# Strassen products of a feed-forward layer: two token halves in one matmul, and a weight sum moved from VectorE to an accumulating transfer

## The chip, the cores and the metric

The kernel runs on one core of a Trainium2 chip. The metric is the device time of one execution in microseconds. The span of a profile runs from the first to the last instruction; the execution's own time is a little longer.

## What is computed

The reference is one layer of a bidirectional encoder on 512 tokens of width 1024:

```python
x = x + 0.5 * swiglu(rmsnorm(x, ffn1_norm), w_gate1, w_up1, w_down1)
h = rmsnorm(x, mix_norm); p = h @ w_in              # attention and Hyena branches
x = x + concatenate([att_out, hy_out]) @ w_out
x = x + 0.5 * swiglu(rmsnorm(x, ffn2_norm), w_gate2, w_up2, w_down2)
return rmsnorm(x, final_norm)

def swiglu(x, w_gate, w_up, w_down):
    return (jax.nn.silu(x @ w_gate) * (x @ w_up)) @ w_down   # inner width 2816
```

Everything is float32 in and out. The change touches only `x @ w_gate` and `x @ w_up` of the two feed-forward layers, and two small waits of the middle part.

## The kernel before, in words

**Split precision.** Each float32 operand is split into a high part in float32r (ScalarE copies it) and a low part (VectorE subtracts the high part). A product of the two operands is three matmuls: high weights by high tokens, high weights by low tokens, low weights by high tokens, all into one PSUM bank.

**Strassen groups.** The inner width is 22 blocks of 128 columns. The first 6 of layer 1 and the first 4 of layer 2 are computed plainly. The others go in pairs `i`, and each pair is done once for the gate (`b = 0`) and once for the up weights (`b = 1`). Call one such (i, b) a group: there are 16 in layer 1 and 18 in layer 2. A group does seven products (a Winograd form of Strassen's scheme) instead of eight. A product (`product`, L2184) contracts 512 rows, so it is 4 steps of 3 matmuls, each 128x128 weights by 256 tokens. A group is thus 84 matmuls. The tokens of the seven products, `xt_hi` and `xt_lo`, were combined once ahead of the loop. The weights are combined anew in each group, in four parts:

- part a: the upper block of the pair as it is loaded, for products 1 and 2 (`raw[2b]`, to `wt_hi`/`wt_lo` places 0 and 1);
- part c: `sums_23[b]`, for products 6 and 7; half of it is a load with an accumulating transfer on top, half a VectorE add (`more_sums`, L1501);
- part d: `raw[2b+1]`, for products 5 and 4; its first half is a load with an accumulating transfer on top;
- part e: `sums_4[b]`, for product 3, the "fourth sum": VectorE adds half of `sums_23[b]` and half of `raw[2b]` (`more_sums`, L1503).

ScalarE makes the high parts (`high_a`, `high_c`, `high_d`, `high_e`), VectorE the low ones (`low_a` to `low_e`), and each low part counts up `part_split`. `sums_23`, `sums_4` and the four `raw` buffers are double buffered by `b`.

**Order on TensorE.** Group k runs products 6, 7, 5, 4, then 1 and 2 of group k+1 (`begin`), then 3 of group k, and so on. Products 6, 1 and 3 are chained in one bank; ScalarE keeps copies on the way (`keep_1`, `keep_2`, `keep_7`), and product 5 waits for `keep_2`, product 4 for `keep_7`. VectorE joins bank and kept copy (`upper_near`, `lower_far`, `lower_near`).

**Queues.** All orders are written out by hand, and each engine works its queue in order. ScalarE's queue in a group is `high_e(k)`, `keep_2(k)`, `high_a(k+1)`, `keep_7(k)`, `high_c(k+1)`, `high_d(k+1)`, `keep_1(k+1)`, then `high_e(k+1)`. SyncE's queue for a group (`group`, L438) is: the load of part a (512 KB, waits for `more_sums` of group k-2), the base of `sums_23` (256 KB, waits for `low_c` of group k-2), the two bases of part d (256 KB each, wait for `low_d` of group k-2). GpSimd's queue (`sums`, L584) waits until the three bases of group k have landed and issues two accumulating transfers from DRAM of 256 KB each. The first group of each layer has waits of its own.

Of the kernel before, what the change touches and what calls it, by code (L numbers as in the profile page):

```python
# [14 lines left out]
P = 128  # L15
# [88 lines left out]
def build(nc, a, out):  # L104
    ctx = ExitStack()
    with ctx:
# [60 lines left out]
        xt_f = [place(f"xt_f{n}", [P, 7, 4, HALF], at=t_at[n])[0] for n in range(2)]  # L167
        xt_lo = [place(f"xt_lo{n}", [P, 7, 4, HALF], F32R, at=t_at[n])[0] for n in range(2)]
        xt_hi = [place(f"xt_hi{n}", [P, 7, 4, HALF], F32R, at=t_at[n] + t_size // 2)[0] for n in range(2)]
        h_f = [place(f"h_f{n}", [P, NF, S], at=h_at[n])[0] for n in range(2)]  # L170
# [110 lines left out]
        x_landed = [sem(f"x_landed{k}") for k in range(KD)]  # L281
        ident_landed, cols_landed, mlp_landed, lam_landed, dft_landed, late_landed, filt_landed = (
            sem(n) for n in ("ident_landed", "cols_landed", "mlp_landed", "lam_landed",
                             "dft_landed", "late_landed", "filt_landed"))
# [18 lines left out]
        lam_dot, lam_exp = sem("lam_dot"), sem("lam_exp")  # L303
        w4_set, filt_sum, filt_read, filt_set = sem("w4_set"), sem("filt_sum"), sem("filt_read"), sem("filt_set")

# [25 lines left out]

        a_landed, base_landed, sums_landed = ([sem(f"{n}{b}") for b in range(2)] for n in ("a_landed", "base_landed", "sums_landed"))
        part_hi, part_split, more_made, s_used = sem("part_hi"), sem("part_split"), sem("more_made"), sem("s_used")
        t_made, t_hi_made, t_split = sem("t_made"), sem("t_hi_made"), sem("t_split")
        kept, joined, gated, hidden = sem("kept"), sem("joined"), sem("gated"), sem("hidden")

# [18 lines left out]

        def more(ffn, b, i, which):

            return turns(2, ffn, b, i, which // 2)

# [26 lines left out]
        def first_half(n):  # L386

            return bank[n][:, 0:HALF]

        def col(name, k=0):  # L390
# [21 lines left out]
        def _(sp):  # L412
# [8 lines left out]
            def others():  # L421

                sp.dma_start(z_t[:], a["c_z"]).then_inc(mlp_landed, 16)
                sp.dma_start(lam_in[:].rearrange("p k d -> p (k d)"), a["lambdas"].to_broadcast([P, 4 * DK])).then_inc(lam_landed, 16)
                sp.dma_start(rel[:], a["rel_bias"]).then_inc(late_landed, 16)
# [69 lines left out]
            def down(wd, n_first):  # L495
                w = wd.rearrange("d p k c -> (d p) k c")
                ffn = 0 if n_first == N_DOWN1 else 1
                for i in range(2):
                    for j in range(4):
                        for c, (k0, kb) in enumerate(CHUNKS):  # L500
                            n = 12 * i + 3 * j + c
                            if n < RAW:
                                if n % 2 == 0:
                                    sp.wait_ge(more_made, more(ffn, n // 2, PAIRS - 1, 4))
# [51 lines left out]
        def _(pool):  # L556
# [9 lines left out]
            def squares(s):  # L566
# [54 lines left out]
        def _(act):  # L621
# [53 lines left out]
            def mlp_highs():  # L675
                act.wait_ge(s_used, 7 * G0[1])
                act.wait_ge(mlp_landed, 16)
# [74 lines left out]
            def high_c(ffn, b, i, used_std=None):  # L752
                act.wait_ge(more_made, more(ffn, b, i, 2))
# [35 lines left out]
            def keep_7(ffn, b, i):  # L789
                act.wait_ge(s_used, used(ffn, b, i, 1))  # L790
                wait(act, joined, joins(ffn, b - 1, i, "far"))
                nc.scalar.copy(chain_7[:], first_half(CHAIN_BANKS[b][2])).then_inc(kept, 1)

# [409 lines left out]
        def _(dve):  # L1203
# [318 lines left out]
            def lower_near(ffn, b, i):  # L1522
# [3 lines left out]
                dst = up_b[:, 0:HALF] if b else silu[:, 1, 0:HALF]  # L1526
                nc.vector.tensor_tensor(dst, first_half(CHAIN_BANKS[b][2]), chain_2[:], ALU.subtract).then_inc(joined, 1)

# [79 lines left out]
            def vectors():  # L1608
                for k in range(2):
                    dve.wait_ge(vec_sum, k + 1)  # L1610
                    nc.vector.tensor_scalar(vec[:, k * S:(k + 1) * S], bank[k][0:HEADS, :], DK ** 0.5, None,
                                            ALU.mult).then_inc(vec_set, 1)
                dve.wait_ge(lam_landed, 16)
                for k in range(2):
# [88 lines left out]
            def filters(t):  # L1703
# [7 lines left out]
                else:  # L1711
                    nc.vector.tensor_tensor(hsum[:, 0, :], total, decay[:, 0, :], ALU.mult).then_inc(filt_read, 1)
                    dve.wait_ge(filt_read, 1)
                    first = hsum[0:1, 0, :]
# [427 lines left out]
        def _(pe):  # L2142
# [49 lines left out]
            def product(ffn, which, b, start=False):  # L2192

                m = M_OF[which]
                high, low = operand(POS[which])
                dst = first_half(CHAIN_BANKS[b][{2: 1, 7: 2, 4: 2}.get(which, 0)])
                for k in range(4):
                    nc.tensor.matmul(dst, high[:, k, :], xt_hi[ffn][:, m, k, :], start=start and k == 0, stop=False, skip_group_check=True)  # L2198
                    nc.tensor.matmul(dst, high[:, k, :], xt_lo[ffn][:, m, k, :], start=False, stop=False, skip_group_check=True)  # L2199
                    ins = nc.tensor.matmul(dst, low[:, k, :], xt_hi[ffn][:, m, k, :], start=False, stop=which in (2, 3, 4) and k == 3,  # L2200
                                           skip_group_check=True)
# [654 lines left out]
```

## Time and profile before

| | |
|---|---|
| time, median of 3 runs | 969.24 us (969.03 to 969.33) |
| the profiled execution's own time | 969.0 us |
| its span | 967.2 us |
| TensorE busy | 960.2 us, 99% |
| VectorE busy | 664.1 us, 69% |
| ScalarE busy | 440.0 us, 45% |
| moved by DMA | 128.69 MB |

Most views give busy time per engine, or the idle time before an instruction with what ended it. The two layers' Strassen groups lie between about 73 and 234 us and between about 656 and 838 us of the span.

### The profile page before, as it was taken

Reading aid. Unit: us, or ns where it says so; the run is one execution under the profiler, and the core shown is the slowest. Engines: PE = TensorE matmul, PEld = TensorE weight load, DVE = VectorE, ACT = ScalarE, POOL = GpSimd, SP = SyncE. Lnnn points to the kernel's source line nnn. Section 1 sums busy time; section 2 is a strip of 40 time slices with the busy share of each in tenths; the row PEclk is TensorE's granted clock in tenths of the full one; section 3 lists DMA queues with packets and bytes.
Section 4 is the critical chain, followed back from the end, with each engine's and each line's share of the span. In section 5 each row is a group of like instructions: output and inputs, shape, how many; then the busy total and the mean of one; then the engine's idle time right before and its main releaser. Section 6 shows DMA issues by size and latency. Waiting matters only on the chain.

```text
span 967.2 us, 15550 instructions
## 1 busy us (share of the span) xinstructions
PE 960.2 (99%) x5755; PEld 839.7 (87%) x5755; DVE 664.1 (69%) x999; ACT 440.0 (45%) x699; POOL 88.1 (9%) x104
## 2 busy tenths in 40 slices
PE   9999999999999999999999999999999999999998
PEld 7889999999888887677777878889999999988887
DVE  6887886777754438868898755788787677743333
ACT  6445665546333233234454563446565554622222
POOL 0011121210011010000000000011111121000100
PEclk9999999999999999999999999999999999999999
DMA  7356777674433346121221332246777767333322
GB/s 233 136 144 171 197 175 192 167 192 139 138 98 100 98 127 238 66 86 48 82 85 44 124 106 91 99 137 159 188 187 182 190 171 183 99 104 99 89 70 87
DMA packets 55031, 128.69 MB, mean 133 GB/s; under 512 B 5955, under 2 KB 14288, under 8 KB 54725
## 3 DMA queue, kind: packets, MB, share of 16 engines
q1 hardware_dynamic: 44452, 107.31, 34.2%
q0 software_dynamic: 10384, 20.67, 12.3%
q8 instruction: 31, 0.51, 0.2%
q14 instruction: 20, 0.16, 0.1%
q10 hardware_dynamic: 144, 0.05, 0.1%
HBM read 123.78 MB, written 4.22 MB: 132 GB/s over the span
## 4 chain that ended last, share of the span: by engine, by line
PE 94%; DVE 3%; issue 1%; ACT 1%; DMA 0%; DVEq 0%; SPq 0%; ACTq 0%
PE bank L2151 14%; PE bank L2153 14%; PE bank L2152 14%; PE bank L2198 12%; PE bank L2199 12%; PE bank L2200 12%; PE bank L2639 1%; PE bank L2640 1%; PE bank L2641 1%; PE bank L2531 1%; PE bank L2285 1%; PE bank L2286 1%; PE bank L2287 1%; ACT prob L960 0%; PE bank L2365 0%
## 5 line engine op out<-in xcount | busy, mean ns | idle before, releaser
L1216 DVE TENSOR_TENSOR w_lo<-raw,w_hi 128x1024 fp32r<-128x1024 f32 (+1 forms) x94 | 113.3, 1205 | 110.2 <-ACT w_hi L630 109.9
L630 ACT CAST w_hi<-raw 128x1024 fp32r<-128x1024 f32 (+1 forms) x94 | 95.0, 1011 | 187.5 <-PE bank L2153 172.4
L2198 PE MATMUL bank<-xt_hi,w_hi 128*128 128x256 f32 x544 | 154.2, 284 | 0.0
L2199 PE MATMUL bank<-xt_lo,w_hi 128*128 128x256 f32 x544 | 153.9, 283 | 0.0
L2200 PE MATMUL bank<-xt_hi,w_lo 128*128 128x256 f32 x544 | 153.9, 283 | 0.0
L2151 PE MATMUL bank<-x_hi,w_hi 128*128 128x512 f32 x320 | 128.5, 402 | 0.1
L2152 PE MATMUL bank<-h_lo,w_hi 128*128 128x512 f32 x330 | 128.4, 389 | 0.0
L2153 PE MATMUL bank<-x_hi,w_lo 128*128 128x512 f32 x320 | 124.8, 390 | 0.0
L2152 PE MATMUL bank<-x_lo,w_hi 128*128 128x512 f32 x320 | 124.7, 390 | 0.0
L2199 PE MATMUL bank<-xt_lo,wt_hi 128*128 128x256 f32 x408 | 115.5, 283 | 0.0
L2200 PE MATMUL bank<-xt_hi,wt_lo 128*128 128x256 f32 x408 | 115.5, 283 | 0.0
L2198 PE MATMUL bank<-xt_hi,wt_hi 128*128 128x256 f32 x408 | 115.5, 283 | 0.0
L2198 PEld LDWEIGHTS bank<-xt_hi,w_hi 128*128 128x128 f32 x544 | 104.4, 192 | 0.4 <-issue 0.3
L2199 PEld LDWEIGHTS bank<-xt_lo,w_hi 128*128 128x128 f32 x544 | 104.4, 192 | 0.0
L2200 PEld LDWEIGHTS bank<-xt_hi,w_lo 128*128 128x128 f32 x544 | 104.4, 192 | 0.0
L2199 PEld LDWEIGHTS bank<-xt_lo,wt_hi 128*128 128x128 f32 x408 | 78.3, 192 | 0.1
L2198 PEld LDWEIGHTS bank<-xt_hi,wt_hi 128*128 128x128 f32 x408 | 78.3, 192 | 0.1
L2200 PEld LDWEIGHTS bank<-xt_hi,wt_lo 128*128 128x128 f32 x408 | 78.3, 192 | 0.0
L2151 PEld LDWEIGHTS bank<-x_hi,w_hi 128*128 128x128 f32 x320 | 60.1, 188 | 17.1 <-issue 5.6
L2152 PEld LDWEIGHTS bank<-h_lo,w_hi 128*128 128x128 f32 x330 | 62.0, 188 | 12.8
L2153 PEld LDWEIGHTS bank<-x_hi,w_lo 128*128 128x128 f32 x320 | 60.1, 188 | 12.8
L2152 PEld LDWEIGHTS bank<-x_lo,w_hi 128*128 128x128 f32 x320 | 60.2, 188 | 12.3 <-issue 0.7
(370 smaller groups left out, 1856.5 us busy)
## 6 DMA issues: line engine op xcount, KB each, us to landing
raw<-in_ffn_w_down SPq DMA_DIRECT2D x32, 512.0 KB, 3.5
raw<-in_ffn_w_gate SPq DMA_DIRECT2D x25, 512.0 KB, 4.4
raw<-in_ffn_w_up SPq DMA_DIRECT2D x25, 512.0 KB, 4.5
raw<-in_w_in SPq DMA_DIRECT2D x24, 512.0 KB, 3.3
raw<-in_ffn_w_gate SPq DMA_DIRECT2D x34, 256.0 KB, 3.2
raw<-in_ffn_w_up SPq DMA_DIRECT2D x34, 256.0 KB, 3.1
raw<-in_ffn_w_down SPq DMA_DIRECT2D x16, 384.0 KB, 3.1
sums<-in_ffn_w_gate SPq DMA_DIRECT2D x17, 256.0 KB, 3.9
```

The source lines that it names most:

```text
L630: nc.scalar.copy(w_hi[:, half, 0:kb, :], raw[:, slot, 0:kb, :]).then_inc(w_hi_made, 1)
L1216: nc.vector.tensor_tensor(w_lo[:, half, 0:kb, :], raw[:, slot, 0:kb, :], w_hi[:, half, 0:kb, :].bitcast(F32), ALU.subtract).then_inc(w_spl ...
L2151: nc.tensor.matmul(dst, w_hi[:, half, k, :], hi, start=first and k == 0, stop=False)
L2152: nc.tensor.matmul(dst, w_hi[:, half, k, :], lo, start=False, stop=False)
L2153: ins = nc.tensor.matmul(dst, w_lo[:, half, k, :], hi, start=False, stop=last and k == kb - 1)
L2198: nc.tensor.matmul(dst, high[:, k, :], xt_hi[ffn][:, m, k, :], start=start and k == 0, stop=False, skip_group_check=True)
L2199: nc.tensor.matmul(dst, high[:, k, :], xt_lo[ffn][:, m, k, :], start=False, stop=False, skip_group_check=True)
L2200: ins = nc.tensor.matmul(dst, low[:, k, :], xt_hi[ffn][:, m, k, :], start=False, stop=which in (2, 3, 4) and k == 3, skip_group_check=True)
L2285: nc.tensor.matmul(dst, hi[:, k, :], h_ops[1][f][0][:, tokens], start=f == 0, stop=False)
L2286: nc.tensor.matmul(dst, hi[:, k, :], h_ops[1][f][1][:, tokens], start=False, stop=False)
L2287: ins = nc.tensor.matmul(dst, lo[:, k, :], h_ops[1][f][0][:, tokens], start=False, stop=f == NF - 1)
L2531: ins = nc.tensor.matmul(bank[6][:], v_nat[:, kt, :], attn_t[:, kt, :], start=kt == 0, stop=kt == NT - 1)
```

## The change

1. **Products 2 and 4.** The low and high tokens now lie in one tensor, `xt_both` (part 0 low, part 1 high). High weights by low tokens and high weights by high tokens become one matmul of 512 columns over a whole PSUM bank, the low result in the first half and the high one in the second; low weights by high tokens is a second matmul of 256 columns into the second half. Product 7, which shares its bank with product 4, goes to the second half too. VectorE then needs two adds instead of one in `upper_near` and `lower_near`.
2. **The fourth sum.** VectorE's add (L1503) is gone. SyncE loads a second copy of half of the upper block into `sums_4[b]` (256 KB), and GpSimd issues an accumulating transfer of `sums_23[b, 0:4]` onto it, from SBUF to SBUF. `high_e` waits for that transfer. `base_landed` now counts four landings.
3. **Small things.** Two semaphores are merged or dropped (`lam_landed`, `filt_read`), outside the groups.

```diff
             def group(ffn, n_first, w, b, i):
...
-                    sp.wait_ge(more_made, more(ffn, b - 2, i, 4))
+                    sp.wait_ge(more_made, more(ffn, b - 2, i))
                 sp.dma_start(raw[:, 2 * b, :, :], upper).then_inc(a_landed[b], 16)
+                if first:
+                    if ffn:
+                        sp.wait_ge(part_split, 4 * G0[1])
+                else:
+                    sp.wait_ge(part_split, fourths(ffn, b - 2, i, "e"))
+                sp.dma_start(sums_4[:, b], upper[:, 4:8, :]).then_inc(base_landed[b], 16)
                 if first:
                     wait(sp, w_used, n_first)
                 else:
...
+            def fours(ffn, b, i):
+
+                pool.wait_ge(more_made, more(ffn, b, i))
+                pool.dma_start(sums_4[:, b], sums_23[:, b, 0:4, :], accum_op=ALU.add).then_inc(four_landed[b], 16)
+
             def sums(ffn, wg, wu):
 
                 for i in range(I0[ffn], PAIRS):
                     for b, w in enumerate((wg, wu)):
-                        pool.wait_ge(base_landed[b], landings(ffn, i, 3))
+                        pool.wait_ge(base_landed[b], landings(ffn, i, 4))
                         pool.dma_start(sums_23[:, b, 4:8, :], w[2 * i][:, 0:4, :], accum_op=ALU.add).then_inc(sums_landed[b], 16)
                         pool.dma_start(raw[:, 2 * b + 1, 0:4, :], w[2 * i + 1][:, 4:8, :], accum_op=ALU.add).then_inc(sums_landed[b], 16)
+                        if b or i > I0[ffn]:
+                            fours(ffn, 1 - b, i if b else i - 1)
+                fours(ffn, 1, PAIRS - 1)
...
             def high_e(ffn, b, i):
-                act.wait_ge(more_made, more(ffn, b, i, 4))
+                act.wait_ge(four_landed[b], landings(ffn, i, 1))
...
                 nc.vector.tensor_tensor(sums_23[:, b, 0:4, :], raw[:, 2 * b + 1, 0:4, :], raw[:, 2 * b, 0:4, :], ALU.add).then_inc(more_made, 1)
-                dve.wait_ge(more_made, more(ffn, b, i, 2))
-                nc.vector.tensor_tensor(sums_4[:, b], sums_23[:, b, 0:4, :], raw[:, 2 * b, 4:8, :], ALU.add).then_inc(more_made, 1)
...
                 dst = up_a1[:] if b else silu[:, 0, 0:HALF]
-                nc.vector.tensor_tensor(dst, first_half(CHAIN_BANKS[b][1]), chain_1[:], ALU.add).then_inc(joined, 1)
+                nc.vector.tensor_tensor(dst, second_half(CHAIN_BANKS[b][1]), chain_1[:], ALU.add).then_inc(near_begun, 1)
+                dve.wait_ge(near_begun, turns(2, ffn, b, i, 1))
+                nc.vector.tensor_tensor(dst, first_half(CHAIN_BANKS[b][1]), dst, ALU.add).then_inc(joined, 1)
...
-                dst = first_half(CHAIN_BANKS[b][{2: 1, 7: 2, 4: 2}.get(which, 0)])
+                n = CHAIN_BANKS[b][{2: 1, 7: 2, 4: 2}.get(which, 0)]
+                if which in (2, 4):
+                    for k in range(4):
+                        nc.tensor.matmul(bank[n][:], high[:, k, :], xt_both[ffn][:, :, m, k, :], start=start and k == 0, stop=False,
+                                         skip_group_check=True)
+                        ins = nc.tensor.matmul(second_half(n), low[:, k, :], xt_hi[ffn][:, m, k, :], start=False, stop=k == 3,
+                                               skip_group_check=True)
+                    ins.then_inc(s_used, 1)
+                    return
+                dst = second_half(n) if which == 7 else first_half(n)
```

`lower_near` gets the same two adds as `upper_near`, with a subtraction of `chain_2` first. `keep_7` reads the second half of its bank.

## Rows read from the trace of the kernel before

**Rows 1.** The page: span, and busy time of each engine.

```profile
span 967.2 us, 15550 instructions
...
PE 960.2 (99%) x5755; PEld 839.7 (87%) x5755; DVE 664.1 (69%) x999; ACT 440.0 (45%) x699; POOL 88.1 (9%) x104
```

**Rows 2.** Windows: length, PE, PEld, DVE, ACT, POOL busy, clock, DMA share, GB/s.

```profile
100.00:150.00 50.00, 50.00 (x419) 50.00 (x418) 40.06 (x60) 30.70 (x52) 8.80 (x10) 1.00 0.74 185
...
250.00:300.00 50.00, 50.00 (x221) 41.32 (x221) 27.51 (x38) 15.55 (x20) 6.30 (x6) 1.00 0.31 94
```

**Rows 3.** Timeline of TensorE in a Strassen group: start, length, line.

```profile
120.02 0.28 PE L2198 MATMUL bank<-xt_hi,w_hi 128*128 128x256 f32 x1
120.14 0.28 PE L2199 MATMUL bank<-xt_lo,w_hi 128*128 128x256 f32 x1
```

**Rows 4.** Timeline of TensorE in the down projection of layer 1.

```profile
300.13 0.39 PE L2151 MATMUL bank<-h_hi_e,w_hi 128*128 128x512 f32 x1
300.36 0.39 PE L2152 MATMUL bank<-h_lo,w_hi 128*128 128x512 f32 x1
```

**Rows 5.** Timeline of GpSimd, groups of layer 1.

```profile
69.37 1.22 POOL L590 DMA_DIRECT2D raw<-in_ffn_w_up  x1
...
201.70 0.87 POOL L589 DMA_DIRECT2D sums<-in_ffn_w_gate  x1 [8.39 <-DMA raw<-in_ffn_w_gate]
202.24 1.22 POOL L590 DMA_DIRECT2D raw<-in_ffn_w_gate  x1
```

**Rows 6.** Timeline of SyncE's queue, the last two base loads of a group.

```profile
197.51 0.33 SPq L457 DMA_DIRECT2D raw<-in_ffn_w_gate  x1
198.04 0.33 SPq L458 DMA_DIRECT2D raw<-in_ffn_w_gate  x1
```

**Rows 7.** DMA issues of those two, each its own window: us to landing.

```profile
raw<-in_ffn_w_gate SPq DMA_DIRECT2D x1, 256.0 KB, 2.9
...
raw<-in_ffn_w_gate SPq DMA_DIRECT2D x1, 256.0 KB, 3.4
```

**Rows 8.** DMA issues from GpSimd at 79.70/80.24, 69.37 and 192.09: us to landing.

```profile
sums<-in_ffn_w_gate POOLq DMA_DIRECT2D x1, 256.0 KB, 3.7
raw<-in_ffn_w_gate POOLq DMA_DIRECT2D x1, 256.0 KB, 5.1
...
raw<-in_ffn_w_up POOLq DMA_DIRECT2D x1, 256.0 KB, 6.7
...
raw<-in_ffn_w_up POOLq DMA_DIRECT2D x1, 256.0 KB, 7.5
```

**Rows 9.** Timeline of ScalarE: `high_e` and `high_a`, with idle time before.

```profile
197.26 0.62 ACT L773 CAST wt_hi<-sums 128x512 fp32r<-128x512 f32 x1 [2.43 <-PE bank L2200]
...
199.05 1.05 ACT L750 CAST wt_hi<-raw 128x1024 fp32r<-128x1024 f32 x1
```

**Rows 10.** Timeline of VectorE: `low_d`, then `low_a` and `more_sums`.

```profile
196.27 1.22 DVE L1492 TENSOR_TENSOR w_lo<-raw,w_hi 128x1024 fp32r<-128x1024 f32 x1
...
200.13 1.23 DVE L1483 TENSOR_TENSOR wt_lo<-raw,wt_hi 128x1024 fp32r<-128x1024 f32 x1 [1.19 <-ACT wt_hi L750]
201.27 0.68 DVE L1501 TENSOR_TENSOR sums<-raw 128x512 f32<-128x512 f32 x1
```

**Rows 11.** Timeline of VectorE: `low_e` of groups 0, 14 (layer 1), 0, 16 (layer 2).

```profile
76.35 0.68 DVE L1496 TENSOR_TENSOR wt_lo<-sums,wt_hi 128x512 fp32r<-128x512 f32 x1
...
218.13 0.69 DVE L1496 TENSOR_TENSOR wt_lo<-sums,wt_hi 128x512 fp32r<-128x512 f32 x1 [0.49 <-ACT wt_hi L773]
...
662.00 0.69 DVE L1496 TENSOR_TENSOR wt_lo<-sums,wt_hi 128x512 fp32r<-128x512 f32 x1
...
821.64 0.69 DVE L1496 TENSOR_TENSOR wt_lo<-sums,wt_hi 128x512 fp32r<-128x512 f32 x1 [0.49 <-ACT wt_hi L773]
```

**Rows 12.** Timeline of ScalarE: `keep_2` of group 14 (layer 1) and 16 (layer 2).

```profile
218.86 0.37 ACT L787 COPY chain<-bank 128x256 f32<-128x256 f32 x1 [0.76 <-PE bank L2200]
...
822.37 0.37 ACT L787 COPY chain<-bank 128x256 f32<-128x256 f32 x1 [0.76 <-PE bank L2200]
```

More of the change, by code:

```diff
@@ L167, in build @@
         xt_f = [place(f"xt_f{n}", [P, 7, 4, HALF], at=t_at[n])[0] for n in range(2)]
-        xt_lo = [place(f"xt_lo{n}", [P, 7, 4, HALF], F32R, at=t_at[n])[0] for n in range(2)]
-        xt_hi = [place(f"xt_hi{n}", [P, 7, 4, HALF], F32R, at=t_at[n] + t_size // 2)[0] for n in range(2)]
+        xt_both = [place(f"xt_both{n}", [P, 2, 7, 4, HALF], F32R, at=t_at[n])[0] for n in range(2)]
+        xt_lo, xt_hi = ([x[:, part] for x in xt_both] for part in range(2))
         h_f = [place(f"h_f{n}", [P, NF, S], at=h_at[n])[0] for n in range(2)]
@@ L281, in build @@
         x_landed = [sem(f"x_landed{k}") for k in range(KD)]
-        ident_landed, cols_landed, mlp_landed, lam_landed, dft_landed, late_landed, filt_landed = (
-            sem(n) for n in ("ident_landed", "cols_landed", "mlp_landed", "lam_landed",
+        ident_landed, cols_landed, mlp_landed, dft_landed, late_landed, filt_landed = (
+            sem(n) for n in ("ident_landed", "cols_landed", "mlp_landed",
                              "dft_landed", "late_landed", "filt_landed"))
@@ L303, in build @@
         lam_dot, lam_exp = sem("lam_dot"), sem("lam_exp")
-        w4_set, filt_sum, filt_read, filt_set = sem("w4_set"), sem("filt_sum"), sem("filt_read"), sem("filt_set")
+        w4_set, filt_sum, filt_set = sem("w4_set"), sem("filt_sum"), sem("filt_set")
         resid_moved = sem("resid_moved")
@@ L330, in build @@
             sem(n) for n in ("fin_set", "fin_turned", "out_turned", "out_even", "out_odd"))
-        a_landed, base_landed, sums_landed = ([sem(f"{n}{b}") for b in range(2)] for n in ("a_landed", "base_landed", "sums_landed"))
+        a_landed, base_landed, sums_landed, four_landed = ([sem(f"{n}{b}") for b in range(2)] for n in ("a_landed", "base_landed", "sums_landed", "four_landed"))
         part_hi, part_split, more_made, s_used = sem("part_hi"), sem("part_split"), sem("more_made"), sem("s_used")
         t_made, t_hi_made, t_split = sem("t_made"), sem("t_hi_made"), sem("t_split")
-        kept, joined, gated, hidden = sem("kept"), sem("joined"), sem("gated"), sem("hidden")
+        kept, near_begun, joined, gated, hidden = sem("kept"), sem("near_begun"), sem("joined"), sem("gated"), sem("hidden")
         dve_chain = sem("dve_chain")
@@ L354, in fourths, with more @@
             return turns(4, ffn, b, i, "acde".index(which) + 1)
-        def more(ffn, b, i, which):
-            return turns(2, ffn, b, i, which // 2)
+        def more(ffn, b, i):
+            return turns(1, ffn, b, i, 1)
         def held(ffn, b, i, which):
@@ L388, in first_half, with second_half @@
             return bank[n][:, 0:HALF]
+        def second_half(n):
+            return bank[n][:, HALF:]
         def col(name, k=0):
@@ L423, in others @@
                 sp.dma_start(z_t[:], a["c_z"]).then_inc(mlp_landed, 16)
-                sp.dma_start(lam_in[:].rearrange("p k d -> p (k d)"), a["lambdas"].to_broadcast([P, 4 * DK])).then_inc(lam_landed, 16)
+                sp.dma_start(lam_in[:].rearrange("p k d -> p (k d)"), a["lambdas"].to_broadcast([P, 4 * DK])).then_inc(mlp_landed, 16)
                 sp.dma_start(rel[:], a["rel_bias"]).then_inc(late_landed, 16)
@@ L503, in down @@
                                 if n % 2 == 0:
-                                    sp.wait_ge(more_made, more(ffn, n // 2, PAIRS - 1, 4))
+                                    sp.wait_ge(more_made, more(ffn, n // 2, PAIRS - 1))
                                 else:
@@ L676, in mlp_highs @@
                 act.wait_ge(s_used, 7 * G0[1])
-                act.wait_ge(mlp_landed, 16)
+                act.wait_ge(mlp_landed, 32)
                 act.wait_ge(pool_moved, 16)
@@ L752, in high_c @@
             def high_c(ffn, b, i, used_std=None):
-                act.wait_ge(more_made, more(ffn, b, i, 2))
+                act.wait_ge(more_made, more(ffn, b, i))
                 act.wait_ge(sums_landed[b], landings(ffn, i, 2))
@@ L791, in keep_7 @@
                 wait(act, joined, joins(ffn, b - 1, i, "far"))
-                nc.scalar.copy(chain_7[:], first_half(CHAIN_BANKS[b][2])).then_inc(kept, 1)
+                nc.scalar.copy(chain_7[:], second_half(CHAIN_BANKS[b][2])).then_inc(kept, 1)
             def gate_a1(ffn, i):
@@ L1526, in lower_near @@
                 dst = up_b[:, 0:HALF] if b else silu[:, 1, 0:HALF]
-                nc.vector.tensor_tensor(dst, first_half(CHAIN_BANKS[b][2]), chain_2[:], ALU.subtract).then_inc(joined, 1)
+                nc.vector.tensor_tensor(dst, second_half(CHAIN_BANKS[b][2]), chain_2[:], ALU.subtract).then_inc(near_begun, 1)
+                dve.wait_ge(near_begun, turns(2, ffn, b, i, 2))
+                nc.vector.tensor_tensor(dst, first_half(CHAIN_BANKS[b][2]), dst, ALU.add).then_inc(joined, 1)
             def hidden_a1(ffn, i):
@@ L1612, in vectors @@
                                             ALU.mult).then_inc(vec_set, 1)
-                dve.wait_ge(lam_landed, 16)
+                dve.wait_ge(mlp_landed, 32)
                 for k in range(2):
@@ L1711, in filters @@
                 else:
-                    nc.vector.tensor_tensor(hsum[:, 0, :], total, decay[:, 0, :], ALU.mult).then_inc(filt_read, 1)
-                    dve.wait_ge(filt_read, 1)
+                    link(nc.vector.tensor_tensor(hsum[:, 0, :], total, decay[:, 0, :], ALU.mult))
                     first = hsum[0:1, 0, :]
@@ L2199, in product @@
                     nc.tensor.matmul(dst, high[:, k, :], xt_lo[ffn][:, m, k, :], start=False, stop=False, skip_group_check=True)
-                    ins = nc.tensor.matmul(dst, low[:, k, :], xt_hi[ffn][:, m, k, :], start=False, stop=which in (2, 3, 4) and k == 3,
+                    ins = nc.tensor.matmul(dst, low[:, k, :], xt_hi[ffn][:, m, k, :], start=False, stop=which == 3 and k == 3,
                                            skip_group_check=True)
```

## The prediction, made before the result was known

> **What bounds the kernel now.** I read the page first: TensorE is busy for 960.2 of 967.2 us [rows 1], so nothing else sets the end, and an edit gains only what it takes off TensorE. The windows show that this holds within the Strassen groups: 50.00 of 50 us busy at a granted clock of 1.00, with the DMA engines at 0.74 and VectorE at 40 of 50 us [rows 2]. No spare time is left on TensorE, and everything else is hidden under it. The timeline of TensorE gives its pitch: 256-column matmuls start every 0.12 us [rows 3], 512-column ones every 0.227 us (0.23 between these two starts; 0.226 is 50 us by 221 matmuls) [rows 2, 4]. A group of 84 matmuls therefore lasts 10.08 us. The profiled execution took 969.0 us, 0.24 us under the median of the runs, and the sum is made against 969.0.
>
> **The new matmuls.** In products 2 and 4 each step loses two 256-column matmuls (0.240 us) and gets one of 512 columns (0.227 us): 0.013 us a step, 8 steps a group, 34 groups: 272 x 0.013 = 3.5 us. Bounds: if a matmul over two token halves costs no less than two, 0; if it costs only the columns, 512 x (0.227 - 0.120)/256 = 0.214 us, then 7.1 us. I take 3.5 us, since the 512-column row is the same kind of matmul. This comes off TensorE only while TensorE is the bound.
>
> **VectorE.** It loses one add of 128x512 a group, 0.68 us like the one that stays [rows 10], and gets two of 128x256, each between half of that and all of it: 0 to +0.7 us a group, on an engine that idles 10 of 50 us [rows 2]. `low_d` moves later by one such add; it ends at 197.49 [rows 10], and TensorE uses it at product 5, two products of 1.44 us after product 3 before it ended, thus at 200.1 at the latest (`high_e` had waited for that end until 197.26 [rows 9]). The 2.6 us cover it, so I cost it at nothing; if the cover were gone, up to 0.7 x 34 = 24 us. The merged semaphores cost nothing: no wait of the middle part gets a later producer.
>
> **The fourth sum, the step that matters.** Two waits are new, and they close a ring across four engines:
>
> 1. SyncE loads the base of `sums_4[b]` for group k+1 only after `low_e(k-1)`, and this load stands ahead of the bases of `sums_23` and of part d in its queue. Before, these waited for `low_c` and `low_d`. All four base loads, and the next part-a load behind them, now start after `low_e(k-1)`.
> 2. GpSimd waits for all four landings of group k+1, issues its two accumulating transfers, and only then issues the fourth sum of group k.
> 3. `high_e(k)` on ScalarE waits for that fourth sum, and `low_e(k)` follows it.
>
> So `low_e(k)` comes one trip around the ring after `low_e(k-1)`. Before, `low_e` needed only VectorE's own add. The trip, from the end of one `low_e` to the end of the next:
>
> - `low_e(k-1)` ends, SyncE issues: 0.1 us (after `low_d` ended at 197.49 it issued at 197.51 [rows 6, 10]).
> - Four base loads, issued some 0.5 us apart [rows 6]. The two last ones landed 2.9 and 3.4 us after issue [rows 7], thus 0.95 us apart. Lower bound: three gaps of 0.5 plus 3.0 = 4.5 us. Upper bound: 2.9 + 3 x 0.95 = 5.8 us, since a fourth 256 KB is in the same queue. I take 4.7, near the lower bound: the 0.95 was measured with an accumulating transfer still on its way (issued at 192.09, landed 7.5 us later [rows 8]), and the ring has none at this point.
> - Landing to GpSimd's issue: 198.04 + 3.4 = 201.4 to 201.70 [rows 5, 7], 0.3 us.
> - Three accumulating transfers. The first lands 3.7 us after issue; a second, issued 0.54 us later, 5.1 us after its own issue, so 1.9 us after the first [rows 5, 8]. With a 512 KB load moving between them the second takes 6.7 to 7.5 us [rows 8]. The third comes from SBUF, which no row shows. If it moves like the others and one behind the other: 3.7 + 2 x 1.9 = 7.5 us. Lower bound, if it moves beside them: issued 1.1 us after the first, 3.7 to land, 4.8 us. Upper bound, with a load between: 9.0 us. I take 7.5, because the pair that nothing disturbed shows one behind the other.
> - Landing to `high_e`, 0.1; `high_e` 0.62 [rows 9]; `low_e` 0.69 [rows 11]: 1.4 us.
>
> Sum: 0.1 + 4.7 + 0.3 + 7.5 + 1.4 = **14.0 us** (bounds 11.1 and 16.6), against the 10.08 us that TensorE needs. The ring becomes the bound. The other conditions of the fourth sum come earlier: `more_sums(k)` is done about 2.7 us after `low_e(k-1)` (0.4 for `keep_2`, `high_a` 1.05, `low_a` 1.2, the add 0.7, less the 0.7 of `low_e` that runs beside [rows 9, 10, 12]), and the 512 KB load of part a, issued just after, moves in the gap between the bases' landing and GpSimd's first bytes.
>
> The Trainium skill ("DMA: Bandwidth & Descriptors", section on the anatomy of one DMA on the GpSimd path) fits such a transfer at 2.0 us plus its bytes by 436 GB/s, 2.6 us for 256 KB. The accumulating ones here take 3.7 us. By the page three in a row would be 3.8 us and the ring 10.3 us, an estimate that would leave the time near 975 us.
>
> **What is late next.** ScalarE's queue is in order, and behind `high_e(k)` stands `keep_2(k)`, for which product 5 waits, then `high_a(k+1)`. So TensorE stops ahead of product 5 of each group, after products 6 and 7.
>
> **The sum.** Layer 1: the fourth sum of group 0 goes out behind the two transfers of group 1. The second was issued at 69.37 [rows 5] and landed 6.7 us later [rows 8], at 76.1; plus 1.9 is 78.0, plus 1.4 is 79.4 for the end of `low_e(0)` (77.0 before [rows 11]). Then 14 trips up to group 14; group 15 has no base loads behind it. 79.4 + 14 x 14.0 = 275.4. `high_e(14)` ends 0.7 earlier, `keep_2` takes 0.37 [rows 12], and product 5 begins at 275.1. Before, product 6 ended at 218.7 (`keep_2` waited for it until 218.86 [rows 12]) and product 5 began one product later, at 220.1. Delay: 55.0 us. Layer 2: `low_e(0)` ends at 662.7 as before [rows 11] (its transfers are out early). 16 trips: 886.7, product 5 of group 16 at 886.4 against 823.7 (822.2 plus 1.44, by the same reading). Delay: 62.7 us. Together 117.7 us. In the two or three groups of each layer that the ring does not hold, the new matmuls give back some 0.3 us. 969.0 + 117.7 - 0.3 = **1086 us**. In general: 1086 + 30 x (trip - 14.0). The 3.5 us are otherwise lost in TensorE's idle time.
>
> **Rivals.**
>
> *The third transfer overlaps* (trip 11.1 to 12.4 us, time 999 to 1038 us). For it: its source is SBUF. Against: the undisturbed pair lands 1.9 us apart though issued 0.54 apart [rows 8]. Chance 0.15.
>
> *A load gets between, or the clock falls* (trip above 15.6 us, time 1134 to 1164 us and over). If the part-a load moves among the accumulating transfers, each such meeting costs 1.6 to 2.4 us (6.7 or 7.5 against 5.1 [rows 8]). TensorE would also idle some 3.7 us in each group, which it never did before at clock 1.00 [rows 2]; if the clock then fell to its half, the five products from 5 to 3 (60 matmuls, 7.2 us) would take up to 14.4 us, and with `keep_2` 0.4 and `high_e` 0.6 ahead and behind the trip would be 15.4 us, or 1128 us. The ring hides a shorter fall. The Trainium skill ("TensorE: Matmul & The Clock Gate", section on HAM oscillation) tells of a loop whose every wait for a transfer lowered the clock again. Chance 0.15.
>
> *The ring stays hidden* (not slower). If a trip is 10.09 us or less (where 1086 + 30 x (trip - 14) meets 969), TensorE stays the bound and keeps its 3.5 us: 965.5 us. One thing would do it: an SBUF-to-SBUF transfer landing in about 2.7 us or less, beside the others, with the bases at their lower bound (11.1 less 1.0). For it: the lower bounds sum to only 1.0 us above TensorE's need. Against: it needs every term at its least. Chance 0.06 for faster, 0.02 for no change.
>
> **Chances and range.** My forecast, a trip of 12.4 to 15.6 us (1038 to 1134 us), 0.62; the others as above. The bounds of the trip give 999 to 1164 us. For 8 in 10 I take 1003 to 1160: this leaves out the hidden ring, the fastest part of the overlap, and the far end. Faster or slower means by over 0.2% (1.9 us), about what a measurement of this kernel can tell: faster 0.06, same 0.02, slower 0.92.
>
> **What the profile after would show.** GpSimd with three issues a group, 14.0 us from one triple to the next in both layers. The longest waits: ScalarE at `high_e` for a DMA into `sums`, and TensorE idle 3 to 4 us ahead of product 5. SyncE's wait at the new load released by `low_e`. TensorE's share near 88%, matmuls of 512 columns in the groups at 0.227 us. Base loads landing about 4.8 us after `low_e`, the fourth sum about 7.5 us after GpSimd's first issue; if the trip is off, one of these two is the term that was mis-sized. I am wrong in kind if TensorE is at 99% in the groups, or waits there for something else than `keep_2`.

## The result

The changed kernel takes 1117.89 us (median, 1115.55 to 1124.53) against 969.13 us: ratio 1.1548, 95% interval 1.1524 to 1.1571. It is slower by 15%, as forecast in kind; the forecast was 1086 us and the range 1003 to 1160 us. The execution in the profile below took 1124.5 us, the longest of the four, so what is read from it belongs to 1124.5 us and not to the median. The chain that ended last had been 94% TensorE. The page of the changed kernel, with its span, its busy times and this chain:

```profile
span 1122.7 us, 15183 instructions
...
PE 1012.0 (90%) x5483; PEld 869.8 (77%) x5483; DVE 671.2 (60%) x1033; ACT 434.0 (39%) x699; POOL 118.4 (11%) x138
...
PE 52%; DMA 30%; DVE 5%; issue 4%; SPq 3%; POOL 3%; ACT 3%; ACTq 0%; DVEq 0%; POOLq 0%
```

TensorE went from 99% to 90% busy [rows 1], and 30% of the chain is now transfers. The windows of the changed kernel, two in the groups of layer 1 and then a short one from 183.5 to 187.0 us (columns as in [rows 2]):

```profile
100.00:150.00 50.00, 40.91 (x266) 38.33 (x266) 28.25 (x43) 19.14 (x34) 10.62 (x12) 0.86 0.62 153
150.00:200.00 50.00, 39.22 (x250) 36.74 (x249) 26.56 (x42) 18.25 (x32) 7.96 (x9) 0.86 0.65 153
...
183.50:187.00 3.50, 2.79 (x13) 2.79 (x14) 2.56 (x4) 1.87 (x5) 0.00 (x0) 0.50 0.44 134
```

In 50 us there were 419 matmuls before [rows 2] and 266 and 250 now; a group now has 76 matmuls, eight of them wide, where it had 84, so at the old pace some 380 would fit. Every other engine is less busy too, and so are the DMA engines (0.62 against 0.74): no engine is full, and all of them wait. The mean granted clock of TensorE is 0.86, and in the short window it is at half, the 1.2 GHz level.

Who waited for whom from 100 to 240 us, changed kernel, total, times and longest:

```profile
POOL sums L604 <- DMA raw<-in_ffn_w_up: 61.9, 5, 13.1
POOL sums L604 <- DMA raw<-in_ffn_w_gate: 61.6, 5, 12.8
ACT wt_hi L791 <- DMA sums<-sums: 58.1, 9, 8.5
...
PE bank L2226 <- ACT chain L805: 28.3, 9, 5.4
```

and the same for SyncE's queue:

```profile
SPq L457 <- DVE wt_lo L1514: 105.9, 9, 14.3
```

These are the ring's links: GpSimd waits for the base loads, `high_e` (L791) for the fourth sum, SyncE's new load (L457) for `low_e` (L1514), and TensorE stops behind `keep_2` (L805), once a group.

One trip of the ring, from the timelines of VectorE, SyncE, GpSimd and ScalarE, in order of time. `low_e(k-1)`, the four base loads and the next part-a load:

```profile
183.64 0.69 DVE L1514 TENSOR_TENSOR wt_lo<-sums,wt_hi 128x512 fp32r<-128x512 f32 x1 [4.94 <-ACT wt_hi L791]
...
184.36 0.33 SPq L457 DMA_DIRECT2D sums<-in_ffn_w_up  x1
184.91 0.33 SPq L462 DMA_DIRECT2D sums<-in_ffn_w_up  x1
185.54 0.33 SPq L467 DMA_DIRECT2D raw<-in_ffn_w_up  x1
185.99 0.36 SPq L468 DMA_DIRECT2D raw<-in_ffn_w_up  x1
187.16 0.33 SPq L451 DMA_DIRECT2D raw<-in_ffn_w_gate  x1
```

GpSimd's three transfers, then `high_e(k)` and `low_e(k)`:

```profile
190.57 0.87 POOL L604 DMA_DIRECT2D sums<-in_ffn_w_up  x1 [12.17 <-DMA raw<-in_ffn_w_up]
191.11 1.22 POOL L605 DMA_DIRECT2D raw<-in_ffn_w_up  x1
191.65 1.58 POOL L597 DMA_DIRECT2D sums<-sums  x1
...
197.80 0.62 ACT L791 CAST wt_hi<-sums 128x512 fp32r<-128x512 f32 x1 [5.86 <-DMA sums<-sums]
...
198.45 0.69 DVE L1514 TENSOR_TENSOR wt_lo<-sums,wt_hi 128x512 fp32r<-128x512 f32 x1 [3.43 <-ACT wt_hi L791]
```

From `low_e` at 183.64 to `low_e` at 198.45 are 14.8 us. The DMA view gives the landings in us from issue: first the base loads at 184.36 and 185.99 (first and fourth), then GpSimd's three:

```profile
sums<-in_ffn_w_up SPq DMA_DIRECT2D x1, 256.0 KB, 2.6
...
raw<-in_ffn_w_up SPq DMA_DIRECT2D x1, 256.0 KB, 4.3
...
sums<-in_ffn_w_up POOLq DMA_DIRECT2D x1, 256.0 KB, 3.7
raw<-in_ffn_w_up POOLq DMA_DIRECT2D x1, 256.0 KB, 5.3
sums<-sums POOLq DMA_DIRECT2D x1, 256.0 KB, 6.1
```

The bases are in at 190.3, 6.0 us after `low_e` ended at 184.33. The three transfers land at 194.3, 196.4 and 197.75. `low_e` of the groups that the prediction used (timeline of VectorE; groups 0 and 14 of layer 1, 0 and 16 of layer 2, against [rows 11]):

```profile
79.48 0.69 DVE L1514 TENSOR_TENSOR wt_lo<-sums,wt_hi 128x512 fp32r<-128x512 f32 x1 [2.84 <-ACT wt_hi L791]
...
289.86 0.70 DVE L1514 TENSOR_TENSOR wt_lo<-sums,wt_hi 128x512 fp32r<-128x512 f32 x1 [7.66 <-ACT wt_hi L791]
...
735.63 0.69 DVE L1514 TENSOR_TENSOR wt_lo<-sums,wt_hi 128x512 fp32r<-128x512 f32 x1 [0.39 <-ACT wt_hi L791]
...
976.41 0.69 DVE L1514 TENSOR_TENSOR wt_lo<-sums,wt_hi 128x512 fp32r<-128x512 f32 x1 [5.73 <-ACT wt_hi L791]
```

14 trips in 210.4 us and 16 in 240.8 us: 15.0 us a trip. Averaged over the 30 trips, from the landing events of the trace: from the end of `low_e` to the last base landing 5.9 us (0.1 of it to SyncE's issue), to GpSimd's issue 0.3, to the start of `high_e` 7.5 (median 7.25), to the end of the next `low_e` 1.3 us.

### The profile page after: what moved, and what is told of

Read it like the earlier page. It is cut to its first block, busy times and chain, and to the rows that moved or that the text cites. A ratio compares the mean times of both kernels' runs of the same rounds, so it can differ in the third digit from the quotient of the medians.

```text
span 1122.7 us, 15183 instructions
## 1 busy us (share of the span) xinstructions
PE 1012.0 (90%) x5483; PEld 869.8 (77%) x5483; DVE 671.2 (60%) x1033; ACT 434.0 (39%) x699; POOL 118.4 (11%) x138
## 4 chain that ended last, share of the span: by engine, by line
PE 52%; DMA 30%; DVE 5%; issue 4%; SPq 3%; POOL 3%; ACT 3%; ACTq 0%; DVEq 0%; POOLq 0%
DMA sums<-sums 18%; PE bank L2170 12%; PE bank L2172 12%; PE bank L2171 12%; DMA raw<-in_ffn_w_up 6%; DMA raw<-in_ffn_w_gate 6%; POOL sums L604 2%; DVE wt_lo L1514 2%; ACT wt_hi L791 2%; PE bank L2667 1%; PE bank L2669 1%; PE bank L2668 1%; SPq L462 1%; PE bank L2559 1%; SPq L467 1%
## 5 line engine op out<-in xcount | busy, mean ns | idle before, releaser
L2226 PE MATMUL bank<-xt_both,w_hi 128*128 128x256 f32 x408 | 130.9, 321 | 103.3 <-ACT chain L805 103.3
L2226 PEld LDWEIGHTS bank<-xt_both,w_hi 128*128 128x128 f32 x408 | 88.0, 216 | 109.8 <-ACT chain L805 88.8
L2228 PE MATMUL bank<-xt_both,w_lo 128*128 128x256 f32 x408 | 127.1, 312 | 0.0
L2227 PE MATMUL bank<-xt_both,w_hi 128*128 128x256 f32 x408 | 126.7, 311 | 0.0
L1514 DVE TENSOR_TENSOR wt_lo<-sums,wt_hi 128x512 fp32r<-128x512 f32 x34 | 23.6, 693 | 152.1 <-ACT wt_hi L791 151.9
L791 ACT CAST wt_hi<-sums 128x512 fp32r<-128x512 f32 x34 | 21.0, 618 | 211.7 <-DMA sums<-sums 208.2
L2228 PEld LDWEIGHTS bank<-xt_both,w_lo 128*128 128x128 f32 x408 | 89.4, 219 | 0.0
L2227 PEld LDWEIGHTS bank<-xt_both,w_hi 128*128 128x128 f32 x408 | 89.2, 219 | 0.0
L2226 PE MATMUL bank<-xt_both,wt_hi 128*128 128x256 f32 x272 | 77.8, 286 | 0.1
L2227 PE MATMUL bank<-xt_both,wt_hi 128*128 128x256 f32 x272 | 77.5, 285 | 0.0
L2228 PE MATMUL bank<-xt_both,wt_lo 128*128 128x256 f32 x272 | 77.4, 285 | 0.0
L2170 PE MATMUL bank<-h_hi_t,w_hi 128*128 128x512 f32 x180 | 70.0, 389 | 0.0
L2172 PE MATMUL bank<-h_hi_t,w_lo 128*128 128x512 f32 x180 | 70.0, 389 | 0.0
```

What stands on the lines that cost most here:

```text
L791: nc.scalar.copy(wt_hi[:, 2], sums_4[:, b]).then_inc(part_hi, 1)
L1514: nc.vector.tensor_tensor(wt_lo[:, 2], sums_4[:, b], wt_hi[:, 2].bitcast(F32), ALU.subtract).then_inc(part_split, 1)
L2170: nc.tensor.matmul(dst, w_hi[:, half, k, :], hi, start=first and k == 0, stop=False)
L2172: ins = nc.tensor.matmul(dst, w_lo[:, half, k, :], hi, start=False, stop=last and k == kb - 1)
```

## Experiments

All are compared with the kernel before on the same chip in the same rounds (median of before 968.86 to 969.02 us). Intervals are 95%.

**The matmuls alone.** The kernel before with item 1 of the change; the fourth sum is VectorE's again.

> The kernel before with the new matmuls alone; the fourth sum stays VectorE's add. Theory (a 512-column matmul over the two token halves takes 0.227 us like any other, and TensorE is the bound): 969.1 - 272 x 0.013 = 965.6 us, TensorE 99% busy in the groups, a group of 9.97 us. Rival A (two halves cost as two matmuls): 969 us. Rival B (the added VectorE adds come onto the path): above 969 us, up to 24 us more.

967.93 us, ratio 0.999 (0.998 to 1.0). A gain, but 0.9 us instead of 3.5; the interval reaches 1.0, but each of the ten runs (967.5 to 968.2 us) is below each of the 13 of before (968.7 to 969.3). The timeline of TensorE in this kernel shows the first cause, at 100.75 to 101.70:

```profile
100.75 0.40 PE L2206 MATMUL bank<-xt_both,w_hi 128*128 128x512 f32 x1
100.98 0.28 PE L2208 MATMUL bank<-xt_both,w_lo 128*128 128x256 f32 x1
101.10 0.40 PE L2206 MATMUL bank<-xt_both,w_hi 128*128 128x512 f32 x1
101.34 0.28 PE L2208 MATMUL bank<-xt_both,w_lo 128*128 128x256 f32 x1
```

and the second, ahead of product 6 of group 1 (once in each layer):

```profile
85.56 0.28 PE L2216 MATMUL bank<-xt_both,wt_lo 128*128 128x256 f32 x1
86.34 0.36 PE L2214 MATMUL bank<-xt_both,w_hi 128*128 128x256 f32 x1 [0.51 <-ACT chain L786]
```

From one 512-column matmul to the next start are 0.236 us on the mean over all groups, not 0.227; a group takes 10.03 us. And TensorE stands still for 0.67 us, waiting for `keep_1` (L786). The kernel before also lost 0.15 us at this place in each layer.

**The fourth sum alone.** The changed kernel with the old matmuls and single adds.

> The changed kernel with the old matmuls of products 2 and 4: the accumulating fourth sum alone. Theory (the ring over SyncE, GpSimd, ScalarE and VectorE sets the pace, TensorE's work lies inside it): the trip stays at 15.0 us and the time at 1118 us within 5 us, the 3.5 us of the matmuls not to be seen. Rival (the new matmuls or the lowered clock are part of the slowdown): the trip is shorter than 15.0 by 1 us or more, 1088 us or less.

1114.45 us, ratio 1.1504 (1.1485 to 1.1523); trip 14.8 us. The transfer of the sum, with its waits, makes the whole loss. Its median is 3.4 us below that of the full change. The two profiled executions differ by more, 1113.8 against 1124.5 us, and their trips by 0.28 us: GpSimd's first issue to `high_e` is 7.2 instead of 7.5 us, since the second transfer lands 1.9 instead of 2.3 us behind the first on the mean. Why is open, and how much of it is scatter between executions too.

**Part a later.** One wait more ahead of the 512 KB load:

```diff
                     sp.wait_ge(more_made, more(ffn, b - 2, i))
+                    sp.wait_ge(sums_landed[1 - b], landings(ffn, i if b else i - 1, 2))
                 sp.dma_start(raw[:, 2 * b, :, :], upper).then_inc(a_landed[b], 16)
```

> The changed kernel, but the 512 KB load of part a of group k+2 also waits until the accumulating transfers of group k+1 have landed, so that it no longer moves right behind the four base loads. Theory A (the base loads landed 5.9 us after low_e instead of 4.8 because that load moves among them): bases at 4.8 to 5.0 us, trip 14.0 us, about 1087 us. Theory B (four loads of 256 KB need 5.9 us by themselves): bases still at 5.9 us, trip 15.0 us, 1118 us; up to 1140 us if the load now meets the fourth sum or comes late for high_a.

1103.72 us, ratio 1.1411 (1.1367 to 1.1454); trip 14.6 us. Neither number came out. The bases moved from 5.9 to 5.8 us only, so theory A is out: the load behind them is not what makes them late. The part after GpSimd's issue shrank more, from 7.5 to 7.1 us, but this part is also 7.2 us with the fourth sum alone and 7.3 us with `keep_2` first (below), where part a is loaded as in the changed kernel. The experiment shows 14 us less in the median, but not for certain in which term.

**Three base loads.** The base of `sums_4` is loaded for the first group of each layer only, GpSimd waits for three landings, and the base of `sums_23` waits for `low_e`. In the later groups the fourth sum is then added onto old contents, so the layer's result is not that of the reference:

```diff
-                sp.dma_start(sums_4[:, b], upper[:, 4:8, :]).then_inc(base_landed[b], 16)
...
-                    sp.wait_ge(part_split, fourths(ffn, b - 2, i, "c"))
+                    sp.wait_ge(part_split, fourths(ffn, b - 2, i, "e"))
```

> The changed kernel without the base load of the fourth sum in all but the first group of each layer (the fourth sum then adds onto old contents, so the gate and up products are not those of the reference); the base of sums_23 waits for low_e in its place. Theory (the base loads move at one rate, about 1.0 us for each 256 KB after a first landing at 2.7 us): bases at 4.9 us, trip 14.0 us, 30 us less: 1088 us. Rival (issue and latency set the landing, or the 512 KB load behind): bases at 5.4 us or more, 1103 us or more.

1079.05 us, ratio 1.1142 (1.1117 to 1.1167); trip 13.7 us. The bases land 4.7 us after `low_e`, 1.2 us earlier than with four. That is about the distance between two landings, and the fourth base load is worth 39 us of the whole.

**ScalarE's order.** `keep_2(k)` ahead of `high_e(k)`:

```diff
-                high_e(ffn, 0, i)
                 keep_2(ffn, 0, i)
+                high_e(ffn, 0, i)
```

and the same for `b = 1`, behind `gate_a2`.

> The changed kernel with keep_2(k) ahead of high_e(k) in ScalarE's queue, so that product 5 does not wait behind the fourth sum. Theory (TensorE's stop at product 5 is only where the ring shows, not what makes it): trip still 14.8 to 15.0 us, 1113 to 1120 us, and TensorE's idle time moves on to product 4, behind keep_7. Rival (the order of ScalarE's queue is the cause): trip 13.5 us or less, 1075 us or less.

1117.64 us, ratio 1.1497 (1.1435 to 1.156); trip 15.0 us. The time did not move. The waits of TensorE in this kernel, 100 to 240 us, show that the stop did:

```profile
PE bank L2218 <- ACT chain L810: 25.7, 9, 3.8
```

It is 25.7 us behind `keep_7` (L810), where it was 28.3 behind `keep_2`. The place where TensorE waits is not the cause of the wait.

**GpSimd's order.** The fourth sum of a group right behind its own two transfers:

```diff
-                        if b or i > I0[ffn]:
-                            fours(ffn, 1 - b, i if b else i - 1)
-                fours(ffn, 1, PAIRS - 1)
+                        fours(ffn, b, i)
```

> The changed kernel with one thing moved in GpSimd's queue: the fourth sum of group k goes out right behind the two transfers of group k, ahead of those of group k+1. Theory (the ring ran through the wait for the bases of group k+1): the fourth sum no longer waits for those, so a trip around what is left (low_e(k), bases of group k+2, their transfers, more_sums, the fourth sum) serves two groups: 5.9 + 0.3 + 5.9 + 0.8 + 3.7 + 1.4 = 18 us for two, under 20 us; time 965 to 995 us, the upper end if the transfers of the next group wait behind this fourth sum and come late for more_sums. Rival (too much traffic in the queues): 1035 us or more.

999.5 us, ratio 1.0319 (1.0302 to 1.0336); a group takes 11.0 us. One line moved gives back 118 of 149 us. The same instructions and bytes are issued. The rest is 4.5 us above the upper end that I had given: two groups take 22 us, where I had worked out 18 to 20.

**A base load of its own.** In `group`, the load of `sums_4`, with its wait for `low_e`, goes behind the other three; GpSimd waits for three landings, and the fourth sum alone for this one:

```diff
                 sp.dma_start(raw[:, 2 * b + 1, 4:8, :], lower[:, 4:8, :]).then_inc(base_landed[b], 16)
+                if first:
+                    if ffn:
+                        sp.wait_ge(part_split, 4 * G0[1])
+                else:
+                    sp.wait_ge(part_split, fourths(ffn, b - 2, i, "e"))
+                sp.dma_start(sums_4[:, b], upper[:, 4:8, :]).then_inc(early_landed[b], 16)
...
+                pool.wait_ge(early_landed[b], 16 + landings(ffn, i, 1))
                 pool.dma_start(sums_4[:, b], sums_23[:, b, 0:4, :], accum_op=ALU.add).then_inc(four_landed[b], 16)
```

> The changed kernel, but the base load of the fourth sum comes last in its group on SyncE and only the fourth sum waits for it; the other three bases wait for low_c and low_d as before. GpSimd's order stays. Theory (it is the wait for low_e ahead of the other bases that closes the ring): TensorE is the bound again in most groups, group time 10 to 11 us, 966 to 1000 us; the upper end if the fourth sum, issued third, lands some us late for keep_2 (I work out 0 to 1 us late a group). Rival (DMA engines too full with 2.3 MB a group, whatever waits): above 1060 us.

1035.08 us, ratio 1.0693 (1.0675 to 1.0711); 12.0 us a group. Better by 83 us, but outside what either theory gave. The DMA view from 100 to 240 us says why (median us to landing):

```profile
sums<-sums POOLq DMA_DIRECT2D x12, 256.0 KB, 7.6
```

The fourth sum, still third in GpSimd's turn and now moving beside base loads, lands 7.6 us after issue instead of 6.1, and holds `high_e` and what stands behind it on ScalarE. By the timelines of ScalarE and VectorE from 151 to 161 us, the late `high_e` puts off `high_a`, this `low_a` and `more_sums`, these `high_c` and `high_d`, and these `low_c` and `low_d`, for which the next bases wait. TensorE ends no long wait on this way. Two of its links in the waits from 100 to 240 us, `high_c` behind `more_sums` and SyncE's load of part d behind `low_d`:

```profile
ACT w_hi L778 <- DVE sums L1520: 20.2, 12, 2.2
...
SPq L461 <- DVE w_lo L1511: 21.5, 12, 2.3
```

**The same with `keep_2` first.**

> The base of the fourth sum last and on its own (as before), and keep_2(k) ahead of high_e(k). With the wait for low_e off the other bases, the fourth sum landed some 10 us after GpSimd's first issue and held keep_2. Theory: it then has until product 3 of its own group, but high_a(k+1) and keep_7(k) still stand behind high_e(k), and product 4 waits for keep_7: one product (1.44 us) of the 1.9 us lost per group comes back, 34 x 1.4 = 49 us: 985 to 995 us. Rival (a ring through low_d and the queues' traffic holds the pace): 1030 us or more.

1031.52 us, ratio 1.0645 (1.0626 to 1.0664). The theory fell and the rival's number came: 3.6 us is all that ScalarE's order gave, with `high_a` still behind `high_e`. The wider ring just described holds 12.0 us a group; the next experiment shows that it goes through GpSimd's turn.

**Both cures.** The own base load and GpSimd's new order together.

> The changed kernel with both cures: the fourth sum right behind its own group's transfers on GpSimd, and its base load last and on its own. The wait for the bases of the next group and the wait for low_e ahead of the other bases are both gone. Theory A (what was left at 999.5 us with the first cure alone, a trip of 11.0 us, was the wait for low_e ahead of the bases): 966 to 975 us, trip 10.0 to 10.2 us. Theory B (it is traffic: 2.3 MB a group, DMA engines 0.88 busy at 11.0 us, which would have to be 0.97 at 10.0): 990 to 1005 us, trip 10.7 us or more.

970.71 us, ratio 1.0019 (1.001 to 1.0029). Windows of the two kernels, GpSimd's order alone first, then both cures:

```profile
100.00:150.00 50.00, 48.11 (x358) 45.46 (x357) 40.42 (x63) 27.57 (x48) 11.36 (x13) 1.00 0.89 223
```

```profile
100.00:150.00 50.00, 50.00 (x380) 47.94 (x380) 41.31 (x66) 30.37 (x53) 13.26 (x15) 1.00 0.93 238
```

Theory A holds: TensorE is busy all 50 us with the DMA engines at 0.93. The traffic of the change fits under TensorE; its waits did not. Against the matmuls alone 2.8 us are left: TensorE's late starts in the groups sum to 4.0 us here and to 1.3 us there.

**One run of columns.** The matmuls alone, the 512-column operand taken from two neighbouring blocks of the high tokens. The low tokens are then left out of products 2 and 4, and the layer's result is not that of the reference:

```diff
-xt_both[ffn][:, :, m, k, :]
+xt_hi[ffn][:, m, min(k, 2):min(k, 2) + 2, :].rearrange("p k c -> p (k c)")
```

> The new matmuls alone, with another moving operand in the 512-column matmul: two neighbouring blocks of the high tokens, one run of 512 columns, instead of a low and a high block 28 KB apart (products 2 and 4 are then not those of the reference). With the two blocks far apart, a 512-column start was followed by the next one after 0.231 to 0.242 us, 0.236 on the mean, not 0.227. Theory A (the jump within the operand costs it): 0.227 to 0.229 us, a group of 9.97 us, 1.5 to 2 us less than the 967.9 us of the new matmuls alone: 966.2 us. Theory B (the change between 512- and 256-column matmuls costs it, one of each a step): 0.236 us again, 967.9 us.

968.12 us, ratio 0.9991 (0.9982 to 1.0); the next start comes again 0.236 us after a 512-column one. The jump between the token halves costs nothing, so theory A is out.

**`gate_b` later.** The matmuls alone, and in ScalarE's queue:

```diff
-                gate_b(ffn, i)
                 high_d(ffn, 1, i)
                 keep_1(ffn, 1, i)
+                gate_b(ffn, i)
```

> The new matmuls alone, with gate_b moved behind high_d and keep_1 in ScalarE's queue. In group 1 of each layer TensorE stood still for 0.67 us (a start 0.79 us after the one before) ahead of product 6, for keep_1, which stood behind gate_b, which waits for the second of the two new VectorE adds. Theory: those two stops go, 967.9 - 1.3 = 966.6 us. Rival (the stop comes from a late base load or from VectorE's later work): 967.9 us. If it holds this is the fastest of all versions.

966.21 us, ratio 0.9973 (0.9962 to 0.9983). The two stops are gone, which is 1.3 of the 1.7 us against the matmuls alone. The 512-column starts also went from 0.236 to 0.234 us on the mean, though the matmuls are the same.

**512-column matmuls together.** The version above, with the four of 512 columns ahead of the four of 256 in products 2 and 4.

> The fastest version so far (the new matmuls alone, gate_b behind keep_1, 966.2 us), with the matmuls of products 2 and 4 in another order: the four of 512 columns first, then the four of 256, instead of one of each in turn. A step of 0.236 + 0.117 us did not change with one run of columns, so the jump in the operand is not it. Theory (the change of length between neighbours costs some 0.006 us a step): the 512-column starts go to 0.227 us and the group to 9.97 us or less, 966.2 - 1.5 = 964.7 us. Rival (a 512-column matmul in this bank and beside this traffic costs 0.236 us however placed): 966.2 us.

965.35 us, ratio 0.9963 (0.995 to 0.9977), the fastest of all. A part of the theory's step: the 512-column starts go from 0.234 to 0.232 us on the mean (0.228 to 0.236 by their place in the four), not to 0.227. Why a 512-column matmul here costs more than in the down projection [rows 4] is mostly open. The operand's layout has no share; of the 0.009 us above 0.227 the place of `gate_b` took 0.002 off and the order of the matmuls another 0.002.

## Why the prediction was right, and where a step missed

**The ring: right.** All links are in the waits above, and the bound moved to it. Three experiments show it and not only argue it: GpSimd's order alone takes 118 us off, both waits cured take all but 2 us off, and ScalarE's order, where TensorE was seen to wait, takes nothing off.

**The trip: 14.0 us forecast, 15.0 measured.** The term that was mis-sized is the four base loads: 4.7 us taken (bounds 4.5 to 5.8), 5.8 measured from SyncE's first issue (5.9 from `low_e`), the upper bound. I had argued that they would move faster with no accumulating transfer beside them. They did not: each landing comes 1.0 to 1.2 us behind the one before, 1.0 to 1.1 with part a held back too, and leaving one load out gave 1.2 us back. The load of part a does not keep to the gap where I had placed it: it lands some 7.4 us after `low_e`, behind the last base and 1.2 us after GpSimd's issue. It costs the bases 0.1 to 0.2 us. The three accumulating transfers were sized well, 7.5 us from issue to landing forecast and 7.4 measured (median 7.15), but the parts differ: second behind first 2.1 us at the median, 2.3 on the mean (1.9 taken), the one from SBUF 1.3 us behind the second (1.9 taken). The other terms held: 0.1, 0.3, 1.3 (1.4 taken). The formula 1086 + 30 x (trip - 14.0) with 15.04 gives 1117 us. That this is close to the median of 1118 is luck: the trip was read from an execution of 1124.5 us, and there the formula lacks 7 us. `low_e(0)` of layer 1 ended 0.8 us later than taken, that of layer 2 came another 0.9 us late against the end of layer 1, and 5.0 us are the price of the clock told under the rivals.

**The price of one transfer.** The first accumulating transfer of a group took 3.7 us in both kernels where nothing disturbed it. The Trainium skill's fit ("DMA: Bandwidth & Descriptors", section on the anatomy of one DMA on the GpSimd path) gives 2.6 us for 256 KB, an estimate. For these accumulating transfers the traces do not agree with it, nor did the ring of 10.3 us come that would follow from it.

**The matmuls.** 3.5 us forecast if TensorE is the bound; alone they gave 0.9. A step saved 0.360 - 0.354 = 0.006 us instead of 0.013, 1.7 us over all groups, and the two stops of 0.67 us, where 0.15 us had been lost before, took 1.0 of that. In the changed kernel, that they are lost in idle time was right.

**VectorE.** I costed its second add at nothing, covered at `low_d`. That cover held; but I had not looked at `gate_b`, which waits for the second add and stands ahead of `keep_1` in ScalarE's queue. It cost 1.7 us by the experiment, 1.3 of it the two stops, in group 1 of each layer.

**The rivals.** The hidden ring did not come, nor the overlap of the third transfer (it runs behind the second). The clock did fall. TensorE had stood still for 3.33 us when the first of these matmuls began, and it ran at half clock; the second began after 3.47 us and ran at full clock (timeline of TensorE, changed kernel):

```profile
184.21 0.58 PE L2226 MATMUL bank<-xt_both,w_hi 128*128 128x256 f32 x1 [3.33 <-ACT chain L805]
...
273.99 0.39 PE L2226 MATMUL bank<-xt_both,w_hi 128*128 128x256 f32 x1 [3.47 <-ACT chain L805]
```

That part of the rival was true, but not its price: `high_e` was released by the fourth sum's landing and not by TensorE in all nine waits from 100 to 240 us, so within the ring the slower matmuls lay in time that it left idle. Behind the last stop of each layer there was no such time. Windows of the changed kernel from product 5 of group 14 (layer 1) and of group 16 (layer 2) on, columns as in [rows 2]:

```profile
290.20:296.10 5.90, 5.86 (x23) 5.50 (x24) 3.29 (x6) 2.48 (x4) 1.40 (x2) 0.50 0.37 88
976.80:982.20 5.40, 5.40 (x21) 5.02 (x22) 2.88 (x5) 2.44 (x4) 1.40 (x2) 0.50 0.29 77
```

From this product 5 to the last matmul of the layer's groups are 16.87 and 16.65 us, where it was 14.28 us before in both: 5.0 us in all that the half clock cost. The changed kernel's groups have 24 stretches at half clock for 32 stops of TensorE. The rule of the Trainium skill ("TensorE: Matmul & The Clock Gate", section on HAM oscillation) is that in a loop with a wait for a transfer the clock falls again in each round. The trace agrees in the main, with a mean of 0.86 from 100 to 200 us, but not at each stop, as the second matmul above shows. TensorE's share came out at 90% and not 88%, since half-clock matmuls count as busy for longer.

## What to carry to other kernels

When work moves from a compute engine to a transfer, draw its waits in the order of each queue, and look for a circle through two queues: a buffer's refill that waits for its last reader, and that reader's input queued behind another refill. If one trip round it takes longer than the busiest engine needs for its work, the trip is the period. In a profile the share of busy time then falls on every engine that carries the work: here TensorE, VectorE, ScalarE and the DMA engines at once. The engine seen waiting may be only the last link. Here it was worth more to take out of the circle what did not need to wait in it (one line in GpSimd's order, and one load on SyncE) than to reorder around the stop.

## What the runs showed of the hardware beyond that

- Four plain loads of 256 KB issued some 0.5 us apart land 1.0 to 1.2 us apart on the mean after a first landing at 2.6 us, and 1.0 to 1.1 us apart with the load of part a held back.
- In the changed kernel an accumulating transfer of 256 KB lands 3.7 us after issue (median); the next follows 2.1 us (source DRAM, 1.5 to 2.1 in the versions with the same ring) and the third 1.3 us (source SBUF) later.
- The matmul behind a 512-column float32r one starts after 0.227 us in the down projection, 0.234 to 0.236 us in turn with 256-column ones, 0.232 us in fours.
- TensorE's granted clock stood at 1.2 GHz in a stretch after a stop of 3.33 us and at 2.4 GHz after one of 3.47 us. The window from 100 to 150 us shows 1.00 in every run with TensorE busy all of it, and also with a base load of its own, where TensorE was busy for 43.93 of 50 us.
